# Weights and activations of 144 blocks multiplied as float32, without splitting

## The edit

Blocks 0 to 63 and 112 to 191 are multiplied as they were loaded, as float32, by activations that aren't split either (`h_raw`, `conv`, `o_raw`); the delta rule's small matrix too. The other blocks are split as before, with a new share between VectorE and GpSimd. Two orders in the mixing stage change: the first SSM chunk runs ahead of the convolution, and the taps of a convolution channel group come in five parts instead of four. Some buffers move.

```diff
+def whole(n):
+    return n < B_VG or B_A <= n < B_B
+SPLIT = [n for n in range(B_END) if not whole(n)]
+NTH_SPLIT = {n: i for i, n in enumerate(SPLIT)}
 def pool_quarters(n):
-    if 10 <= n < 14:
+    if whole(n):
         return 0
-    if 14 <= n < 32:
-        return 4
-    if 32 <= n < 66:
+    if n < 66:
         return 2
     return 1
...
     for q in range(4):
-        if n + 2 < limit:
+        if n + 2 < limit and not whole(n + 2):
             yield ("split", n + 2, q)
...
-            for part in range(4):
+            for part in range(5):
                 yield ("taps", c, part)
...
     def branches():
+        yield from ssm(range(1))
         yield from convolution()
-        yield from ssm()
+        yield from ssm(range(1, 8))
...
-    phase = [place("phase0", 153, 2, 4, T), place("phase1", 104, 2, 4, T)]
+    phase = [place("phase0", 153, 2, 4, T), place("phase1", 64, 2, 4, T)]
...
         def take(n):
-            pe.wait_ge(hi_ready, 4 * (n + 1))
+            if whole(n):
+                pe.wait_ge(slot_loaded[n % NSLOT], 16 * (n // NSLOT + 1))
+                return
...
-            pairs = ((w[0], xs[0]), (w[0], xs[1]), (w[1], xs[0])) if not weights_move else \
-                ((w[0], xs[0]), (w[1], xs[0]), (w[0], xs[1]))
+            if len(w) == 1:
+                pairs = ((w[0], xs[0]),)
...
-                    quarter(*at, n, wait_conv, (conv_hi, conv_lo), 8)
+                    quarter(*at, n, wait_conv, (conv,), 8)
...
-                last = passes((small_hi, small_lo), (h_hi, h_lo), ps[:, 4, 32 * t:32 * t + 32],
-                              lambda a: a[:, k, :], lambda v: v[:, k, t * P:(t + 1) * P], k == 0, k == NCH - 1,
-                              weights_move=True)
+                last = mm(ps[:, 4, 32 * t:32 * t + 32], h_raw[:, k, t * P:(t + 1) * P], small_w[:, k, :],
+                          k == 0, k == NCH - 1)
...
-                quarter(*at, at[0] - at[0] % 2, wait_end, (h_hi, h_lo), NCH)
+                quarter(*at, at[0] - at[0] % 2, wait_end, (h_raw,), NCH)
...
-                out_quarter(*at, False, wait_o(0))
+                out_quarter(*at, False, lambda k: pe.wait_ge(*core_dve.of(k // 2, "done")))
...
             elif what == "phase_start":
                 c, = at
-                pool.wait_ge(*conv_pe.of(0, "square"))
                 pool.wait_ge(phase_ready, c)
```

More of the change, by code:

```diff
@@ L149, in lo_counts @@
     for n in range(B_END):
-        g += pool_quarters(n)
-        d += 4 - pool_quarters(n)
+        if not whole(n):
+            g += pool_quarters(n)
+            d += 4 - pool_quarters(n)
         on_dve.append(d)
@@ L257, in convolution @@
                 yield None
-            for part in range(4):
+            for part in range(5):
                 yield ("taps", c, part)
-                if part < 3:
+                if part < 4:
                     yield None
@@ L274, in fill, with ssm @@
             yield ("phase", c, n)
[L276 to L280, removed]
+    filling = iter(())
+    def ssm(chunks):
+        nonlocal filling
+        if 0 in chunks:
+            yield ("load_bc", 0)
+            yield None
+        for c in chunks:
             yield from filling
@@ L518, in delta_order @@
     n = B_A
-    for i in range(2):
-        for q in range(4):
-            yield ("split", n + i, q)
     for p in range(8 + Z_LATE):
@@ L565, in out_order @@
         for q in range(4):
-            if n + 2 < B_END:
+            if n + 2 < B_END and not whole(n + 2):
                 yield ("split", n + 2, q)
@@ L676, in build @@
     glu = place("glu", 104, 8, T + TAPS - 1)
-    conv_hi, conv_lo, conv = place("conv_hi", 185, 8, T, dtype=F32R), \
-        place("conv_lo", 113, 8, T, dtype=F32R), place("conv", 113, 8, T)
+    conv = place("conv", 113, 8, T)
     conv_sq = place("conv_sq", 104, 8, T)
     gates = place("gates", 121, 32, T)
-    sig, mean = place("sig", 161, 2, T), place("mean", 163, T)
+    sig, mean = place("sig", 185, 2, T), place("mean", 187, T)
     disc = place("disc", 181, 10, 32)
-    phase = [place("phase0", 153, 2, 4, T), place("phase1", 104, 2, 4, T)]
+    phase = [place("phase0", 153, 2, 4, T), place("phase1", 64, 2, 4, T)]
     work = [place("work0", 161, 2, 4, T), place("work1", 169, 2, 4, T)]
@@ L730, in build @@
     small_w = place("small_w", 134, NCH, 32)
-    small_hi, small_lo = place("small_hi", 136, NCH, 32, dtype=F32R), place("small_lo", 134, NCH, 32, dtype=F32R)
     x3_sq = place("x3_sq", 145, NCH, T)
@@ L791, in build @@
     end_act = Steps([sem("end_act")], [f"square{g}" for g in range(4)] + ["root", "root2"]
-                    + [f"hi{g}" for g in range(4)])
+                    )
     end_dve = Steps([sem("end_dve")], [f"add{g}" for g in range(4)] + ["inverse", "r1", "r2"]
                     + [f"x{g}" for g in range(4)] + ["inverse2"] + [f"h{g}" for g in range(4)])
-    end_lo_dve, end_lo_pool = sem("end_lo_dve"), sem("end_lo_pool")
-    small_act, small_dve, small_pe = sem("small_act"), sem("small_dve"), sem("small_pe")
+    small_pe = sem("small_pe")
     decay_act = Steps([sem("decay_act")], ["beta", "exp", "ln", "neg_a", "dk", "eg"])
@@ L908, in take @@
         def take(n):
-            pe.wait_ge(hi_ready, 4 * (n + 1))
+            if whole(n):
+                pe.wait_ge(slot_loaded[n % NSLOT], 16 * (n // NSLOT + 1))
+                return
+            pe.wait_ge(hi_ready, 4 * (NTH_SPLIT[n] + 1))
             if LO_DVE[n]:
@@ L916, in halves_of @@
             width = PLAN[n][3]
-            return [v.rearrange("p (k n) -> p k n", n=width) for v in (w_hi[n % NHI], w_lo[n % NSLOT])]
+            if whole(n):
+                return [w_raw[n % NSLOT].rearrange("p (k n) -> p k n", n=width)]
+            return [v.rearrange("p (k n) -> p k n", n=width) for v in (w_hi[NTH_SPLIT[n] % NHI], w_lo[n % NSLOT])]
         def passes(w, xs, out_, wk, xk, start, stop, weights_move=False):
-            pairs = ((w[0], xs[0]), (w[0], xs[1]), (w[1], xs[0])) if not weights_move else \
-                ((w[0], xs[0]), (w[1], xs[0]), (w[0], xs[1]))
+            if len(w) == 1:
+                pairs = ((w[0], xs[0]),)
+            elif weights_move:
+                pairs = ((w[0], xs[0]), (w[1], xs[0]), (w[0], xs[1]))
+            else:
+                pairs = ((w[0], xs[0]), (w[0], xs[1]), (w[1], xs[0]))
             for i, (a, b) in enumerate(pairs):
                 lhs, rhs = (wk(a), xk(b)) if not weights_move else (xk(b), wk(a))
-                last = nc.tensor.matmul(out_, lhs, rhs, start=start and i == 0, stop=stop and i == 2,
+                last = nc.tensor.matmul(out_, lhs, rhs, start=start and i == 0, stop=stop and i == len(pairs) - 1,
                                         skip_group_check=True)
@@ L934, in wait @@
                 g = k // 4
-                pe.wait_ge(h_hi_ready, 4 * use + g + 1)
+                if use == 0:
+                    pe.wait_ge(h_norm, g + 1)
+                    return
+                pe.wait_ge(h_hi_ready, 4 * (use - 1) + g + 1)
                 if g % 2:
-                    pe.wait_ge(h_lo_pool, 2 * use + g // 2 + 1)
+                    pe.wait_ge(h_lo_pool, 2 * (use - 1) + g // 2 + 1)
                 else:
-                    pe.wait_ge(h_lo_dve, 2 * use + g // 2 + 1)
+                    pe.wait_ge(h_lo_dve, 2 * (use - 1) + g // 2 + 1)
             return wait
@@ L993, in tensor @@
             elif what == "mm":
-                quarter(*at, B_U, wait_h(0), (h_hi, h_lo), NCH)
+                quarter(*at, B_U, wait_h(0), (h_raw,), NCH)
             elif what == "evac":
@@ L1001, in wait_conv @@
         def wait_conv(k):
-            pe.wait_ge(conv_hi_ready, k // 4 + 1)
-            pe.wait_ge(conv_lo_ready, k // 4 + 1)
+            pe.wait_ge(*conv_act.of(0, ("silu", k)))
         value_bank = [0]
@@ L1011, in tensor @@
                 if PLAN[n][0] == "conv_out":
-                    quarter(*at, n, wait_conv, (conv_hi, conv_lo), 8)
+                    quarter(*at, n, wait_conv, (conv,), 8)
                 else:
-                    quarter(*at, n - n % 2, wait_h(0), (h_hi, h_lo), NCH)
+                    quarter(*at, n - n % 2, wait_h(0), (h_raw,), NCH)
             elif what == "value":
@@ L1169, in wait_end @@
         def wait_end(k):
[L1170 to L1176, removed]
+            pe.wait_ge(*end_dve.of(1, f"h{k // 4}"))
         use_bank(4)
-        pe.wait_ge(small_act, 1)
-        pe.wait_ge(small_dve, 1)
+        pe.wait_ge(small_loaded, 16)
         for t in range(2):
@@ L1204, in out_quarter @@
             w = halves_of(n)
+            xs = (o_raw,) if whole(n) else (o_hi, o_lo)
             banks = ((0, 1), (2, 7))[g % 2]
@@ L1222, in out_quarter @@
                 if token_major:
-                    last = passes(w, (o_hi, o_lo), ps[:, b, :], lambda a: a[:, kl, :],
+                    last = passes(w, xs, ps[:, b, :], lambda a: a[:, kl, :],
```

(83 more changed lines are left out.)

15 lines of the change are left out of this document (removed).

## The program it belongs to

```python
# first block
h = rmsnorm(x, norm_mix)
proj = h @ w_in                              # 2048 x 7168: convolution 2048, SSM 1024, gates 4096
branch_conv = conformer_conv(...)            # glu, 31 taps, layernorm, silu, then @ conv_w_out
branch_ssm = s5_ssm(...)                     # scan, gelu, then (z @ w_val) * sigmoid(z @ w_gate)
gates = sigmoid(proj[..., 3072:] + b_gate)
x = x + (gates0 * branch_conv + gates1 * branch_ssm) @ w_out
x = rmsnorm(x + peer(rmsnorm(x, norm_ffn), ...), norm_final)
# second block
h = x + gated_deltanet(rms_norm(x, w0), ...) # @ a_w_in (2048 x 8224), 16 heads in chunks of 64, @ a_w_out
y = chunk_band_attention(rms_norm(h, w1), ...)  # @ b_w_in, 16 heads, @ b_w_out
```

## Where the time went without the edit

| | before |
|---|---|
| time, median of 3 runs | 3782.0 us (3779.41 to 3783.74) |
| profiled execution, its own time | 3782.42 us |
| its span in the trace | 3781.1 us |
| granted TensorE clock, mean | 0.89 |
| TensorE busy | 3095.7 us (82%) |
| VectorE busy | 2269.5 us (60%) |
| GpSimd busy | 1589.4 us (42%) |
| ScalarE busy | 1144.9 us (30%) |
| splitting a quarter of a block: ScalarE, VectorE, GpSimd | 620, 916, 1426 ns |

### Profiler output for the unedited kernel

How to read it: one execution, slowest core, us unless ns; L and a number is a source line. 1 busy time by engine, 2 the same in 40 slices (tenths; PEclk the granted TensorE clock), 3 DMA queues, 4 the chain that set the end, 5 groups by cost and what they waited for, 6 DMA issues and landing times.

```text
span 3781.1 us, 43340 instructions
## 1 busy us (share of the span) xinstructions
PE 3095.7 (82%) x17636; PEld 2426.7 (64%) x17636; DVE 2269.5 (60%) x3213; ACT 1144.9 (30%) x2181; POOL 1589.4 (42%) x1352
## 2 busy tenths in 40 slices
PE   6756767798777777778778888799888889899999
PEld 6756666698733333333333333798888878899997
DVE  4897777655566766555544443576555544565663
ACT  3323323344311111112000001444333333454553
POOL 1745999322355555555555553123222222221221
PEclk9878888899988898988888889799888889999999
DMA  4322333454599999999999998233222212444444
GB/s 167 125 89 95 109 106 105 146 177 145 201 368 402 400 399 396 404 412 376 422 421 422 422 421 351 76 129 107 95 88 86 86 66 102 166 161 163 159 154 145
DMA packets 118854, 837.99 MB, mean 222 GB/s; under 512 B 12928, under 2 KB 14976, under 8 KB 17920
## 3 DMA queue, kind: packets, MB, share of 16 engines
q0 software_dynamic: 73728, 536.90, 34.7%
q1 hardware_dynamic: 40320, 287.33, 21.4%
q10 hardware_dynamic: 4608, 10.99, 0.9%
HBM read 833.08 MB, written 2.10 MB: 221 GB/s over the span
## 4 chain that ended last, share of the span: by engine, by line
PE 55%; DMA 16%; DVE 13%; POOL 12%; ACT 3%; issue 2%; ACTq 0%; POOLq 0%; DVEq 0%
PE ps L924 33%; PE ps L929 22%; DMA v_buf<-v_tab,expert 15%; DVE conv L1490 5%; POOL phase L2427 4%; POOL u_buf L2519 3%; POOL w_lo L2427 3%; POOL phase_tmp L2427 2%; DVE u_buf L1788 2%; DVE qkv L1490 1%; DVE h_raw L1490 1%; DVE w_lo L1482 1%; DVE top_i L1728 1%; DVE top L1726 0%; DMA x_tok<-x 0%
## 5 line engine op out<-in xcount | busy, mean ns | idle before, releaser
L929 PE MATMUL ps<-v_buf,diag 128*128 128x512 f32 x2048 | 1019.1, 661 | 296.8 <-DMA v_buf<-v_tab,expert 270.7
L2427 POOL TENSOR_TENSOR w_lo<-w_raw,w_hi 128x512 fp32r<-128x512 f32 x356 | 503.6, 1426 | 1324.9 <-ACT w_hi L2039 1324.9
L929 PEld LDWEIGHTS ps<-v_buf,diag 128*128 128x128 f32 x2048 | 430.4, 213 | 874.1 <-issue 563.2
L924 PE MATMUL ps<-h_hi,w_hi 128*128 128x256 f32 x2944 | 874.6, 297 | 138.9 <-DVE glu L1482 66.0
L1482 DVE TENSOR_TENSOR w_lo<-w_raw,w_hi 128x512 fp32r<-128x512 f32 x732 | 638.4, 916 | 370.5 <-ACT w_hi L2039 370.2
L924 PE MATMUL ps<-h_lo,w_hi 128*128 128x256 f32 x2944 | 850.6, 289 | 0.0
L924 PE MATMUL ps<-h_hi,w_lo 128*128 128x256 f32 x2944 | 849.6, 289 | 0.0
L1788 DVE CUSTOM_DVE_ANT_0 u_buf<-u_buf,h_tok 128x2048 f32<-128x2048 f32 x256 | 578.6, 2289 | 292.1 <-DMA u_buf<-u_tab,expert 291.9
L2039 ACT ACTIVATE w_hi<-w_raw 128x512 fp32r<-128x512 f32 x1088 | 601.0, 620 | 389.3 <-PE ps L924 362.2
L924 PEld LDWEIGHTS ps<-h_hi,w_hi 128*128 128x128 f32 x2944 | 583.7, 198 | 157.0 <-issue 145.3
L924 PEld LDWEIGHTS ps<-h_lo,w_hi 128*128 128x128 f32 x2944 | 584.1, 198 | 5.8 <-issue 5.5
(11 more groups left out here) (262 smaller groups left out, 4062.3 us busy)
## 6 DMA issues: line engine op xcount, KB each, us to landing
w_raw<-weights SPq DMA_DIRECT2D x272, 1024.0 KB, 4.8
u_buf<-u_tab,expert POOLq DMA_INDIRECT x256, 11.5
v_buf<-v_tab,expert POOLq DMA_INDIRECT x256, 12.1
x_tok<-x ACTq DMA_DIRECT2D x2, 1024.0 KB, 18.2
bc<-bcT ACTq DMA_DIRECT2D x8, 256.0 KB, 2.6
x_tok<-x ACTq DMA_DIRECT2D x1, 2048.0 KB, 7.9
hankel<-rel_rev ACTq DMA_DIRECT2D x1, 2048.0 KB, 9.7
out<-y SPq DMA_DIRECT2D x8, 256.0 KB, 4.5
```

The costliest lines, as they stand in the source:

```text
L924: last = nc.tensor.matmul(out_, lhs, rhs, start=start and i == 0, stop=stop and i == 2, skip_group_check=True)
L929: return nc.tensor.matmul(out_, lhsT, rhs, start=start, stop=stop, skip_group_check=True)
L2427: return nc.gpsimd.tensor_tensor(out_, a, b, op)
```

## On the chip

New time over old: 0.9695, so faster.

The kernel with the change takes 3663.35 us (median of 4 runs, 3660.22 to 3674.68) beside 3780.7 us for the kernel before in the same session: a ratio of 0.9695, 95% interval 0.9672 to 0.9717, or 117 us less. The forecast was 3730 us in a range of 3640 to 3805: the direction and the range held, the size was less than half of what came.

What follows compares the result with a forecast made beforehand. It took TensorE as the limit in the delta stage but not in the mixing stage, where it waits for VectorE. Terms +113, -45, -25, -5 and -90 us sum to -52: 3730 us, 8 in 10 between 3640 and 3805.

Steps and rivals of the forecast that it cites:

- The surcharge of float32: Outside the mixing stage: unsplit multiplications cost TensorE 1.28 us more per block of 16, +113 us over 88 blocks.
- the 45: Delta stage: 45 us back, as scalar, vector and pool queues no longer hold core steps behind splits.
- The step that gave 25 us for the start of the delta stage: Delta stage's start: the 18.6 us wait for small_lo goes and 96 records become 64, -25 us.
- the SSM input and the start: Ahead of the mixing stage: float32 surcharge of 1.28 us a block, and no splitting at the very start, -5 us.
- about 490 instead of 581, -90 us: Mixing stage: VectorE's convolution, then TensorE's remaining blocks with the scans' multiplications, about 490 us instead of 581, -90 us.
- the convolution's part: Mixing stage, first part: VectorE's convolution with the first scan takes some 215 us.
- the rest: Mixing stage, second part: TensorE's 31 remaining blocks at 7.2 us with the scans' own multiplications, some 275 us.
- The strongest way to the other side: Mixing stage: scans and phases stay a waiting chain, only 20 us back, float32 surcharge wins, about 3800 us; slower 0.17.

## Looking back

### Why the prediction was right in direction and too small

**Main cause.** The kernel is 117 us faster because the mixing stage (the convolution, and the scan of the SSM branch in eight chunks) no longer carries the splitting on GpSimd, VectorE and ScalarE; it takes 455.6 us instead of 603.5. That is 148 us less, of which the stages behind it take 31 back. The order that moved with it is no cause: with the old order put back the kernel took 3661.91 us against 3663.35. The load is: with the old split work done again by the three engines on constants, for nobody's use, the stage ended at 700.8 us as before (700.5), and with GpSimd's part of it alone at 662.7 us, which is 111 of the 149 us.

**What limits the stage.** The forecast said that TensorE was not the limit there and that freeing the other engines would count. That was right: all its waits there fell from 210 to 34 us, although its busy time grew from 390 to 422 us. Its granted clock moved with the load: 0.96 in that stage after, and 0.86 with the whole old split load put back.

**The surcharge of float32.** The forecast took 1.28 us more for a block of 16 multiplications, from 0.448 us for one in float32 and 0.368 for three split passes. The 0.448 was a little too much: it is the time of a short run from first start to last end. In long runs a float32 multiplication took 0.435 us and three split passes 0.361 (816 in 98.15 us), which makes 1.18 us a block. In the delta rule the forecast was a surcharge of 80 x 1.28 = 102 us, less 45 given back by queues free of splits: 57 us, and 57 us was measured (a period of the delta stage takes 102.34 us instead of 95.3). The agreement is partly luck: the 45 was an estimate without a row behind it, only the sum was measured, and with 1.18 us a block the surcharge would be some 95 us and what came back 38. The step that gave 25 us for the start of the delta stage came out well too, at 22, but from other terms: its wait for a split matrix was to go whole (18.64 us) and went by 10, and 5 us of waiting for the first split block, which the forecast didn't count, went as well. With the mixing stage changed alone the kernel took 3629.59 us, so the delta rule's half is a loss of some 34 us. Outside the mixing stage the forecast was +38 us with the SSM input and the start, and +31 came.

**The step that failed is "about 490 instead of 581, -90 us".** It was 455.6 instead of 603.5, -148. The forecast put the stage's end at 614 us (119, plus 490, less 5 at the start, plus some 10 for the eight blocks of the SSM input ahead of it); it came at 551.6, 62 us earlier. The stage has two parts, up to the sum of squares that normalises the convolution and behind it:

- 22 us: the old stage was read as beginning at 119 us, the end of one merged piece of the chain of waits; it began at 97, where the SSM input's last result is evacuated.
- 6 us: the SSM input and the start, +5 forecast, -1 measured.
- 14 us: the convolution's part, 215 us forecast, 201 measured. The forecast gives no working for the 215. VectorE's 201 us there before, less 11 us of splitting and with some 23 for a first scan, make an estimate of 213 us, so it fits the taps (the convolution's multiply-adds) at their measured mean. But that mean, 732 ns, was itself made by the splitting on GpSimd: beside splits that followed each other a tap took 1393 ns, and with GpSimd idle 485. The mean fell to 532 ns, 48 us for 240 taps. The part became shorter by less than that, as VectorE no longer fills it: it is busy for 160.8 of the 201 us.
- 20 us: the rest, 275 us forecast, 254.6 measured. It held 33.5 blocks of 6.9 us, 231 us, and not 31 of 7.2, 223 us; so that term came out 8 us larger. What the forecast added to it for the scans' own multiplications, 52 us, was 23, of which the multiplications of seven chunks were 15.5.

The first is a misreading of a view, and the last a term without a row behind it. The third is the physical one: an engine's busy time was treated as a sum of independent costs. In the slow stage GpSimd's subtractions lengthened VectorE's taps, and taking work off the one shortened instructions on the other. With GpSimd's load put back alone, the taps went back from 532 to 742 ns and that part grew by 54 us, and the scans waited 99 us for the factors that GpSimd makes for them (their phases) and the other part grew by 56 us.

**The strongest way to the other side** was that the scans and GpSimd's phases stay a chain of waits, at about 3800 us. It didn't come: with GpSimd free, TensorE goes through seven chunks of 33.55 us without one wait. How little was missing shows with GpSimd's subtractions alone put back, which nothing uses: 3774.16 us, within 0.3% of before.

### What to carry to other kernels

Cheaper side work can be worth a dearer product: here three passes became one multiplication that takes 1.2 times as long as the three, and it paid where TensorE had been waiting (-148 us) and cost where it was the limit (+57 us in 80 blocks); choose by stage. Before reading an instruction's mean as its price, look at which stretches have the neighbouring engine at work: the mean may contain the very load that the change removes. And take a stage's edges from a landmark in the work, not from the edge of a merged piece of a chain.

### What was not expected of the hardware

**VectorE's taps and GpSimd's reads.** A tap of the convolution (a multiply-add with two inputs in SBUF, 128x256 float32) took 485 ns with GpSimd at rest and 639 ns on average with it busy for 34 of 51 us. These are VectorE's groups after, first 144 to 195 us, then 200 to 285 us, where GpSimd ran nothing:

```profile
L1496 DVE SCALAR_TENSOR_TENSOR conv<-glu,par,conv 128x256 f32<-128x256 f32 x73 | 46.6, 639 | 2.6
...
L1496 DVE SCALAR_TENSOR_TENSOR conv<-glu,par,conv 128x256 f32<-128x256 f32 x159 | 77.1, 485 | 5.6
```

Beside GpSimd's subtractions of 128x512, put back on constants and one behind the other, it took 1373 ns, where one of those took 1447. Beside fills of 1809 ns that only write, one behind the other, it took 485 ns again (492 on average over that run's 240 taps). The Trainium skill, "SBUF — State Buffer", section "Who interferes with whom", says that a VectorE instruction with two SBUF inputs contends with a GpSimd instruction that reads SBUF and not with one that only writes it. The runs agree, with these numbers.

**A VectorE instruction that starves.** The first tap of a channel group, a tensor_scalar with one input, takes 0.41 us alone. With GpSimd only filling scratch with zeros, 136 times, six of the eight began beside a fill: three ended just behind the last fill of their run (2.30, 13.56 and 29.38 us), and three got in between two fills (0.66, 0.76 and 2.07 us). From the timeline of that run, one tap of each kind with the fills around it:

```profile
225.32 13.56 DVE L1501 TENSOR_SCALAR conv<-glu,par 128x256 f32<-128x256 f32 x1
...
210.72 28.02 POOL L2426 MEMSET w_hi<- 128x2048 f32 x16 [17.51 <-PE ps L945]
...
270.84 0.76 DVE L1501 TENSOR_SCALAR conv<-glu,par 128x256 f32<-128x256 f32 x1
...
255.67 28.16 POOL L2426 MEMSET w_hi<- 128x2048 f32 x16 [16.94 <-PE ps L945]
```

The first run of fills ended at 238.74 us and its tap at 238.88. The same section of the Trainium skill's page says of VectorE instructions in a mode that takes both port pairs, which a tensor_scalar can enter under conditions, that whoever issues first gets the pair shared with GpSimd for its whole instruction while the other fully blocks. No run here shows which mode the tap was in. By one instruction's hold it would have waited 1.8 us at most, an estimate from the fills' mean; the trace shows the longer taps waiting through the fills that followed as well. Why some got in between and others didn't stays open. It may also be why the ten runs of that kernel spread over 56 us; that wasn't tested.
